# Stage seams of a diffusion-backbone step reworked, and one-hot gate tables written by VectorE alone

### What is the reference?

```python
def trunk_layer(x, mod, s0, latent, ln1_w, ln2_w, mix_w, peer_w):
    sh1, sc1, g1, sh2, sc2, g2 = jnp.split(mod, 6, axis=-1)
    h = rmsnorm(x, ln1_w) * (1 + sc1) + sh1
    mix, states = token_mixers(h, s0, latent, *mix_w)   # projection, conv, two bidirectional chunk scans, out projection
    x = x + g1 * mix
    h = rmsnorm(x, ln2_w) * (1 + sc2) + sh2
    x = x + g2 * peer(h, *peer_w)
    return x, states

def peer(h, wq, keys, u_tab, v_tab):                    # 16384 experts, 8 heads x top 16 of 128 x 128
    ...
    top, pos = lax.top_k(cand, PEER_TOPK)
    idx = jnp.take_along_axis(cand_idx, pos, axis=-1)
    g = jax.nn.softmax(top, axis=-1).astype(h.dtype)
    ...
        act = jax.nn.gelu(jnp.einsum('tkd,td->tk', u_tab[ix], hx))
        return jnp.einsum('tk,tkd->td', gx * act, v_tab[ix])
```

### What does the change do?

Seven places change. Front: the modulation vectors come from products with the two conditioning columns as weights and 256 matrix columns as data; the two rows are copied and turned into columns by small products. Projection: GpSimd's queue loads the second modulation's weights, and the last convolution store is issued after three token stores. Chunk terms: two segments of the first chunk run earlier, and the first mixer tile and the norm weights are loaded there. Hidden stage: in steps 0 to 59 VectorE subtracts `u_lo`, at eight places (`rest`) of each tile's choice; the first one-hot table is written with its gates by eight operations, without ScalarE; the first gates, hidden units and four value blocks of the output stage are loaded there. Outputs: squares and their sums go to ScalarE tile by tile, and the last tile is finished in halves.

```diff
 # front, TensorE
-                for v in range(2):
-                    for k in range(KD):
-                        mm = pe.matmul(g.ps[6 + j % 2][:, 2 * v:2 * v + 2], wm[j][:, k, v * P:(v + 1) * P], cs[:, k, :],
-                                       start=(k == 0), stop=(k == KD - 1), skip_group_check=True)
+                for k in range(KD):
+                    mm = pe.matmul(g.ps[6 + j % 2][0:2, 0:2 * P], cs[:, k, :], wm[j][:, k, :], start=(k == 0), stop=(k == KD - 1))
+                mm.then_inc(group_done, 1)
+            def columns(j):
+                pe.wait_ge(row_ready, j + 1)
...
+                for v in range(2):
+                    mm = pe.matmul(g.ps[j % 2][:, 2 * v:2 * v + 2], row[0:2, j % 2, v * P:(v + 1) * P], g.ident[0:2, 0:2], start=True, stop=True)
 # projection
+            def load_mod(n):
+                if n >= 2:
+                    pool.wait_ge(mod_done, 2 * (n - 1))
+                pool.dma_start(wm[n % 2][:], g.w_modT[n]).then_inc(wm_loaded[n % 2], 16)
...
+            store_conv(NB - 2, 0)
+            for t in range(NQ):
+                store_tile(0, t)
+            store_conv(NB - 1, 1)
 # chunk terms
+                if n == NT - 3:
+                    sp.wait_ge(out_stored[0], 48 * (n // 2))
+                    first = [[a] for a in g.mx_first[0:5]]
+                    mix_load(sp, g, 0, *first, [g.mx_loaded])
...
+                if n == 0:
+                    for q in (2, 3):
+                        segment(pe, g, q, g.ps[q], ORDER[0]).then_inc(seg_done, 1)
 # hidden stage, SyncE
+            def first_v():
+                for b in range(2):
+                    sp.wait_ge(g_stored[b], 16 * (CHUNKS // 2 + 1))
+                sp.dma_start(g.gt0[:], g.gates_d[:, :, 0:BL, :].rearrange("j p b t -> p j (b t)")).then_inc(g.ou_gates[0], 16)
+                sp.dma_start(g.ga0[0][:], g.s_d[0]).then_inc(g.ou_a[0], 16)
+                for k in range(BL):
+                    sp.dma_start(g.vw0[k][0][:], g.peer_v[:, k, :]).then_inc(g.ou_v[k], 16)
...
+                if e == NE - 3:
+                    first_v()
 # hidden stage, ScalarE
-            def put_gates(r, s):
-                act.wait_ge(hot_ready, r * 2 + 1)
-                for q in range(G):
-                    z = act.activation(one[s][:, q], one[s][:, q], ACT.Identity, scale=sel3[:, 2, r * G + q:r * G + q + 1])
-                z.then_inc(pair_ready, 1)
 # hidden stage, GpSimd
-                if e + 2 < H1 or H2 <= e + 2 < NE:
+                if H2 <= e + 2 < NE:
                     low(e + 2)
 # hidden stage, VectorE
+            def rest(t, i):
+                for e in range(2 + (H1 - 2) * (8 * t + i) // (8 * NT), 2 + (H1 - 2) * (8 * t + i + 1) // (8 * NT)):
+                    dve.wait_ge(u_hi_ready, e + 1)
+                    dve.tensor_tensor(u_lo[e % 2][:], uw[e % 2][:], f(u_hi[e % 2][:]), ALU.subtract).then_inc(u_lo_ready, 1)
...
-                for i, hot in enumerate((one[s], two[s])):
-                    z = dve.tensor_tensor(hot, numbers, sel3[:, i, r * G:(r + 1) * G].unsqueeze(2).broadcast_to([P, G, P]), ALU.is_equal)
-                    z.then_inc(hot_ready, 1)
+                for q in range(G):
+                    t = r * G + q
+                    z = dve.tensor_scalar(one[s][:, q], iota[:], sel3[:, 0, t:t + 1], sel3[:, 2, t:t + 1], ALU.is_equal, ALU.mult)
+                z.then_inc(hot_ready, 1)
+                z = dve.tensor_tensor(two[s], numbers, sel3[:, 1, r * G:(r + 1) * G].unsqueeze(2).broadcast_to([P, G, P]), ALU.is_equal)
+                z.then_inc(hot_ready, 1)
 # outputs, ScalarE
-            root(1)
-            root(2)
+            def sums(c, t, y):
+                act.wait_ge(sum_ready, c - 2)
+                act.activation(y, x[t], ACT.Square, scale=D ** -0.5, accum_out=ss[:, c:c + 1]).then_inc(squared, 1)
+                act.wait_ge(squared, c - 2)
+                act.activation(ss[:, c:c + 1], ss[:, c:c + 1], ACT.Sqrt, bias=eps).then_inc(root_done, 1)
```

More of the change, by code:

```diff
@@ L10 @@
+import math
 from contextlib import ExitStack
@@ L213, in _, with rows @@
             dve.wait_ge(small, 48)
+            def rows(k):
+                dve.wait_ge(group_done, k + 1)
+                dve.tensor_copy(row[:, k % 2], g.ps[6 + k % 2][0:2, 0:2 * P]).then_inc(row_ready, 1)
             def gains(k):
-                dve.wait_ge(group_done, k + 1)
-                own.link(dve.tensor_tensor(col[:, k], g.ps[6 + k % 2][:, 0:4].rearrange("p (v s) -> p v s", v=2), bcol[:, k], ALU.add))
+                dve.wait_ge(cols_done, k + 1)
+                own.link(dve.tensor_tensor(col[:, k], g.ps[k % 2][:, 0:4].rearrange("p (v s) -> p v s", v=2), bcol[:, k], ALU.add))
                 own.link(dve.scalar_tensor_tensor(g.gain[:, 0, k], col[:, k, 1], 1.0, lnc[:, k], ALU.add, ALU.mult))
@@ L225, in rest @@
                 dve.tensor_tensor(g.hT_lo[:, k, :], g.hT[:, k, :], f(g.p_hi[:, k, :]), ALU.subtract)
-            gains(0)
+            rows(0)
             for k in range(KD):
                 if k + 1 < KD:
-                    gains(k + 1)
-                rest(k)
+                    rows(k + 1)
+                gains(k)
+                if k:
+                    rest(k - 1)
+            rest(KD - 1)
         @block.tensor
@@ L258, in _ @@
             turn(8)
-            for j in range(1, KD):
+            vectors(1)
+            pe.wait_ge(copied, NT)
+            columns(0)
+            for j in range(2, KD):
                 vectors(j)
+                columns(j - 1)
+            columns(KD - 1)
 def twin(nc, ctx, name, shape):
@@ L745, in _ @@
                 t, s = ORDER[n], n % 2
-                for q in range(4):
-                    act.wait_ge(seg_done, 4 * n + q + 1)
+                for i, q in enumerate(range(4) if n else (2, 3, 0, 1)):
+                    act.wait_ge(seg_done, 4 * n + i + 1)
                     for h in range(4):
@@ L870, in _ @@
                 pe.wait_ge(qT_ready, n + 1)
-                for q in range(4):
+                for q in range(4 if n else 2):
                     if q == 2 and n:
@@ L907, in _, with mix_load @@
                 mm.then_inc(r_done, 1)
+def mix_load(sp, g, n, rec, cfr, qT, c_in, zg, loaded):
+    s, rows = n % 2, slice(n * P, (n + 1) * P)
+    for dst, src in ((rec[s][:], g.rec_d[rows, :]), (cfr[s][:], g.cfr_d[n]), (qT[s][:], g.q_d[n]),
+                     (c_in[s][:], g.xbc_d[6 * P:, :].rearrange("(c p) t -> p c t", p=P)[:, :, rows]),
+                     (zg[s][:, 0:W_], g.tok_d[rows, NDT:NDT + W_]), (zg[s][:, W_:], g.tok_d[rows, NDT + 4 * W_:NDT + 5 * W_])):
+        sp.dma_start(dst, src).then_inc(loaded[s], 16)
 def mix_tokens(nc, g):
@@ L919, in mix_tokens @@
         sem = lambda n: new_sem(nc, ctx, f"mx_{n}", sems)
-        rec, cfr, qT, c_in = pair("mxrec", [P, 3 * W_]), pair("mxcfr", [HD, W_]), pair("mxqT", [HD, HEADS, P]), pair("mxC", [P, 2, P])
-        zg, xt = pair("mxzg", [P, 2 * W_]), pair("mxx", [P, D])
+        first = g.mx_first
+        rec, cfr, qT, c_in, zg = ([a, sb(f"{n}1", shape)] for n, shape, a in (
+            ("mxrec", [P, 3 * W_], first[0]), ("mxcfr", [HD, W_], first[1]), ("mxqT", [HD, HEADS, P], first[2]),
+            ("mxC", [P, 2, P], first[3]), ("mxzg", [P, 2 * W_], first[4])))
+        xt = pair("mxx", [P, D])
         sf, sr = pair("sf", [P, W_]), pair("sr", [HD, HEADS, 2, HD])
@@ L948, in _ @@
         def _(sp):
[L949 to L954, removed]
             def load_x(n):
@@ L1374 @@
 RING1, RING2 = 8, 12
+BL = 4
 U1 = 128
@@ L1801, in outputs @@
         ms_ready, root_done, chain, fin, stored = (sem(n) for n in ("ms", "root", "chain", "fin", "st"))
+        sum_ready, squared, eps_in = sem("sum"), sem("sq"), sem("eps")
+        eps, last_eps = ss[:, 12:13], ss[:, 13:14]
+        HD_ = D // 2
         ctx.callback(clear_sems, nc, sems)
@@ L1814, in loads @@
                     sp.dma_start(vw[s][:], g.peer_v[:, one, :].rearrange("p o d -> p (o d)")).then_inc(v_loaded[s], 16)
-                    sp.dma_start(a[s][:], g.s_d[one, :, :].rearrange("o p t -> p (o t)")).then_inc(a_loaded[s], 16)
-            gates(0, 0)
-            loads(0, 0)
-            sp.wait_ge(v_loaded[1], 16)
+                    load_a(j * BL + k, s)
+            for k in range(1, BL):
+                load_a(k, k)
             gates(1, 1)
@@ L1826, in _ @@
                     loads(m * 2 + i, i)
-            for n in range(NT):
+            for n in range(NT - 1):
                 sp.wait_ge(fin, n + 1)
@@ L1830, in _ @@
                 sp.dma_start(g.y_all[t * P:(t + 1) * P, :], x[t]).then_inc(stored, 16)
-            sp.wait_ge(stored, 16 * NT)
+            for q in range(2):
+                sp.wait_ge(fin, NT + q)
+                cols = slice(q * HD_, (q + 1) * HD_)
+                sp.dma_start(g.y_all[(NT - 1) * P:, cols], x[NT - 1][:, cols]).then_inc(stored, 16)
+            sp.wait_ge(stored, 16 * (NT + 1))
         @block.scalar
@@ L1853, in _ @@
                 ready(NE - RING + s, s, NE // RING - 1)
```

(78 more changed lines are left out.)

98 lines of the change are left out of this document (56 added, 42 removed).

### What did one profiled run look like?

One profiled execution on the slowest core, in us unless ns is written; L12 is line 12 of the kernel. 1 busy time (PEld: TensorE's weight loads), 2 busy tenths in 40 slices (PEclk: granted clock), 3 DMA queues, 4 the chain that ended last, 5 costly groups with the idle time before them and its releaser, 6 DMA issues. The chain is left out here.

```text
span 3479.0 us, 50590 instructions
## 1 busy us (share of the span) xinstructions
PE 3309.6 (95%) x18014; PEld 3010.6 (87%) x18014; DVE 2695.8 (77%) x4867; ACT 1258.6 (36%) x2307; POOL 1407.5 (40%) x948
## 2 busy tenths in 40 slices
PE   7989989698899999998999999997999999999997
PEld 7989989554799999998999999997888888888886
DVE  4455337696577688988888888883899999999998
ACT  4222235243323222222777777772222222222221
POOL 0000012110111466766855555533465555565550
PEclk6999999899899999999999999998999999999999
DMA  4345334542111477776999999977999999999993
GB/s 164 124 135 179 119 109 147 185 141 79 54 37 37 141 257 271 259 265 216 372 367 346 349 347 347 346 293 283 327 376 359 369 375 359 370 368 365 364 366 153
DMA packets 377007, 880.30 MB, mean 253 GB/s; under 512 B 31808, under 2 KB 200272, under 8 KB 372656
## 3 DMA queue, kind: packets, MB, share of 16 engines
q1 hardware_dynamic: 255488, 396.29, 34.4%
q0 software_dynamic: 115312, 422.26, 32.4%
q10 hardware_dynamic: 6080, 60.30, 4.3%
HBM read 740.55 MB, written 138.18 MB: 253 GB/s over the span
## 5 line engine op out<-in xcount | busy, mean ns | idle before, releaser
L1864 POOL DMA_INDIRECT hT<-peer_v,hT x372 | 546.9, 1470 | 445.2 <-DVE hrow L1885 325.6
L1724 PE MATMUL ps<-h_hi,u_hi 128*128 128x384 f32 x2048 | 693.4, 339 | 7.7 <-PEq L95 7.7
L1724 PE MATMUL ps<-h_lo,u_hi 128*128 128x384 f32 x2048 | 685.4, 335 | 0.0
L1724 PE MATMUL ps<-h_hi,u_lo 128*128 128x384 f32 x2048 | 685.3, 335 | 0.0
L1987 PE MATMUL ps<-v_hi,a_hi 128*128 128x512 f32 x1536 | 599.1, 390 | 22.6 <-DVE ga_rest L1902 20.2
L1987 PE MATMUL ps<-vw_rest,a_hi 128*128 128x512 f32 x1536 | 598.6, 390 | 0.0
L1987 PE MATMUL ps<-v_hi,ga_rest 128*128 128x512 f32 x1536 | 598.5, 390 | 0.0
L1885 DVE SCALAR_TENSOR_TENSOR hrow<-hT,dots,hrow 128x1024 f32<-128x1024 f32 x372 | 457.4, 1286 | 0.0
L1724 PEld LDWEIGHTS ps<-h_hi,u_hi 128*128 128x128 f32 x2048 | 385.6, 188 | 7.9 <-issue 7.9
L1724 PEld LDWEIGHTS ps<-h_lo,u_hi 128*128 128x128 f32 x2048 | 385.6, 188 | 0.0
L1724 PEld LDWEIGHTS ps<-h_hi,u_lo 128*128 128x128 f32 x2048 | 385.0, 188 | 0.0
(11 more groups left out here) (358 smaller groups left out, 5793.7 us busy)
## 6 DMA issues: line engine op xcount, KB each, us to landing
uw<-u_T SPq DMA_DIRECT2D x128, 512.0 KB
vw<-peer_v SPq DMA_DIRECT2D x128, 512.0 KB, 11.4
s_d<-so SPq DMA_DIRECT2D x256, 192.0 KB
gates_d<-big ACTq DMA_DIRECT2D x24, 2048.0 KB
gt<-gates_d SPq DMA_DIRECT2D x32, 1536.0 KB
ga<-s_d SPq DMA_DIRECT2D x128, 384.0 KB
wmr<-w_modT SPq DMA_DIRECT2D x32, 512.0 KB, 4.2
tok_d<-st SPq DMA_DIRECT2D x54, 216.0 KB, 4.2
```

What stands on the lines that cost most here:

```text
L1724: mm = pe.matmul(g.ps[4 + 2 * s + b][:, 0:HALF], u[s][:, k, :], h[:, k, b * HALF:(b + 1) * HALF], start=(k == 0 and i == 0), stop=(k == KD ...
L1864: pool.indirect_dma_start(rows[n % NU], None, g.v_rows, bass.IndirectOffsetOnAxis(ap=g.pick[m % GT][:, m // GT:m // GT + 1], axis=0)).then ...
```

### How fast was the old version?

| | |
|---|---|
| time, median of 3 runs | 3489.09 us (3481.14 to 3490.67) |
| profiled execution, its own time | 3480.71 us |
| span in the trace | 3479.0 us |
| TensorE busy | 3309.6 us (95%) |
| VectorE busy | 2695.8 us (77%) |
| ScalarE busy | 1258.6 us (36%) |
| GpSimd busy | 1407.5 us (40%) |
| HBM traffic over the span | 253 GB/s |

### Did it help?

New time over old: 0.9884, so faster.

The changed kernel takes 3445.22 us (median, 3443.68 to 3448.66) against 3486.03 us for the kernel before in the same series; the ratio is 0.9884, 95% interval 0.9867 to 0.9902. In a later series the same two kernels gave 3450.05 and 3478.79 us, ratio 0.9917 (0.9901 to 0.9934). The two profiled executions differ by 32.0 us of span (3479.0 and 3447.0 us), and this is what the traces can account for.

| stretch, up to the first product of the next | before, us | after, us | difference |
|---|---|---|---|
| front | 86.4 | 70.2 | -16.2 |
| projection and convolution | 387.3 | 387.5 | +0.2 |
| chunk terms | 178.8 | 171.8 | -7.0 |
| mixing | 232.9 | 234.6 | +1.7 |
| score lists | 251.3 | 251.9 | +0.6 |

The account below looks back on a forecast made before the run. The prediction took TensorE to bound the kernel, losing time between stages: 3489 us, less 67 us of savings, plus 24 us for moves onto VectorE, gives 3446 us, 8 times in 10 between 3410 and 3488 us.

Parts of the forecast that it names:

- 67 us of gain: Whole kernel: the savings expected where TensorE loses time between stages, together about 67 us.
- 24 us of cost: Hidden stage: the charge for two moves of work onto VectorE, 10 us and 14 us.
- the seams between the stages: Stage boundaries: what TensorE loses lies there, and most of the change works there; about 67 us less.
- the front: Modulation products before the projection: 64 products in place of 256, 18 us less, provided that the clock rises.
- The gap before the output products: Start of the gated output: the 19.0 us wait becomes the gate product and splits alone, 14 us less.
- The mixer: First mixer tiles: two load waits of 24.8 us; the first load starts a stage earlier, 16 us taken back.
- the smaller seams: Projection and scan: smaller losses between stages, which may give 14 us.
- The tail: Behind TensorE's last product: 14.9 us lose 5 us, since sums of squares go to ScalarE.
- lockstep: First part of the hidden stage: 58 subtractions move onto busy VectorE; some stalls are likely, charged at 10 us.
- this relief: First part of the hidden stage: GpSimd, freed of its subtractions, may speed VectorE; no size was given.
- The one-hot tables: Gate stage: eight narrow VectorE operations replace one of 1.222 us; they should overlap somewhat, charged at 14 us.
- The bound of eight times 346 ns: Gate stage: eight narrow operations take up to 2.77 us, 149 us over 96 groups, against 101.2 us of VectorE idle.

### Why was the prediction right, and where its terms were not?

The time of 3446 us, the direction and the range held. That the time came within 1 us is luck: the sum had errors on both sides, with 67 us of gain and 24 us of cost, a net of 43 us. The traces show 33 us of gain outside the hidden steps and 1 us of cost within them, a net of 32 us, and the medians are 41 us apart in one series and 29 us in another.

**The main cause is the seams between the stages, and the largest is the front.** Computing the modulation with the two conditioning columns as weights brought the projection's first product forward by 16.2 us (18 us were forecast). With the old front alone put back the kernel took 3468.15 us instead of 3450.05 us on the same chip, 18.1 us more. The forecast named two reasons, 64 products in place of 256 and a higher clock. The first compares unlike counts: the code had 128 products and now has 64 and 16 small ones, and the trace records two instructions for each, 256 and 160. Only the clock is borne out: at a granted clock of 0.90 a group of 16 old products took 4.07 us, a group of the new form takes 4.07 us at 1.00, and an old group at 0.50 takes 6.83 us. The Trainium skill, page "TensorE: Matmul & The Clock Gate", Part 1, says that the chip sets this clock by how busy TensorE has been. The trace does not agree for the old form: its products kept TensorE busy for all of 45.9 us, and the clock stayed at the lower level of 1.2 GHz. The last seven groups took 45.1 us before (from 35.4 to 80.5 us) and 29.6 us after (from 32.5 to 62.0 us), 15.5 us less; they began 2.9 us earlier, and 2.2 us are given back before the projection, where TensorE now waits 8.2 us and not 6.0 us.

**The gap before the output products** shrank from 19.4 to 11.4 us, where a gain of 14 us was forecast. The forecast held that only the gate product and the splits would be left of the wait; this step failed. These take 3.9 us, but the hidden stage has still to end, and the output stage's first operation on VectorE starts 7.5 us after the last hidden product does (2381.86 against 2374.3 us). In the kernel before, the new stage's first request came 3.7 us after it (2397.40 against 2393.75 us): asking for the loads two steps early held up the last stores, so that the last copies of hidden units came 3.2 us late. With these loads asked for at the stage's end, the copies were on time, but the loads came later and the gap was 3.8 us longer.

**The mixer and the smaller seams were the largest wrong terms.** Of the mixer's two waits for loads, 24.8 us together, 16 us were to be won, and 14 us at smaller seams. Chunk terms and mixing together gained 5.3 us, the projection nothing. Only the first wait, 12.9 us, was in the change's reach: the first tile's load had landed, but its products then waited 6.4 us for the stage to begin, and 6.4 or 6.5 us in every other trace of a kernel with this load. The second tile waited 14.4 us, after 11.9 us before, because 4096 KB of output weights were asked for 1 us ahead of its loads. ScalarE asks for them once the first tile has landed, so loading that tile early pulled them forward; before the change they were asked for behind four of the second tile's six loads (652.47 after 652.27 us). With these weights asked for later the wait fell to 3.6 us and the stage became only 3.1 us shorter: TensorE then waited 5.2 us for VectorE in front of the next products, and ran at a granted clock of 0.50 where it had 0.75. A wait was taken for its worth. What the smaller seams gave is not settled: the chunk terms took 178.8 us in the one trace before and 171.8 to 175.8 us in nine traces with the new order, and no run puts the first tile's load or the new order back by itself.

**The tail**, from the start of the last product to the end, shrank from 15.3 to 10.2 us, in every trace after the change, and 5 us were forecast. No run puts the old tail back by itself, so its cause is read from the trace alone.

**The first part of the hidden stage** was charged with 10 us for lockstep, in which TensorE waits for VectorE's subtractions. It got 2.5 us shorter, 3.6 us with the turn behind it. The 58 subtractions cost VectorE 71.0 us, but its busy time in the stretch fell from 435.9 to 416.1 us: GpSimd's subtractions of 2.56 us each had stretched its other work. With the subtractions back on GpSimd a dot product of a gathered row took 1.39 us in the mean instead of 1.22 us, and the way from the first hidden to the first one-hot product 4.6 us more (516.4 and 511.8 us). The prediction had named this relief and given it no number, and had charged stalls that came to 1.4 us of TensorE's time; that was the failed step. The Trainium skill, page "SBUF — State Buffer", section "SBUF: two separate sides", says that VectorE with two SBUF inputs and GpSimd take one shared port pair in turns; the trace agrees, with 1.39 against 1.22 us.

**The one-hot tables** were charged with 14 us and cost 3 to 5 us. The bound of eight times 346 ns was too high: the operations take 367 ns each but start every 258 ns, so 89 us came to VectorE, less than the 101.2 us in which it had waited for TensorE. The forecast had seen the overlap but had only a bound for its size. With the pass back on ScalarE the stretch took 699.7 us; it takes 702.2 to 704.0 us with narrow operations, and the difference lies in its first 50 us: TensorE waits 2.2 us there for a low part that VectorE subtracts behind its tables (0.5 us with ScalarE's pass), and the granted clock is 0.92 and not 0.97. So this part of the change, by itself, is a small loss; the gain comes from the rest.

Single executions of one kernel differ by up to 11 us (3449.03 to 3459.99 us), and the projection and convolution took between 382.8 and 389.7 us in traces of kernels that have the same instructions there. This is why the lengths of stretches decide here, and why a difference of 3 us in a stretch of which there is one trace before counts for little.

### What carries over to other kernels?

Price a wait on the critical engine by what would hold the same products next, not by its length: 10.3 us won at one product were 3.1 us for the stage. Before a load is moved forward, look at what else it sets off: here one early load pulled 4096 KB ahead of the next tile, and another held up the last stores. Work can be moved onto an engine that is 84% busy if its idle time is spent waiting for the bottleneck, and it can even win if it takes an engine with a shared memory path out of its way; look at the durations of that engine's other operations before and after. Where a tensor stage is slow at full occupancy, look at the granted clock first and turn the product so that the long side streams.

### What did the hardware show that was not expected?

The granted clock fell to 0.50 and stayed there while TensorE was busy without a pause on products of 128x128 weights with two columns of data (45.9 of 45.9 us), and also when a product with 256 columns followed each of them (55.4 of 55.4 us). With products of 256 columns and two columns of weights, and only the small products that turn the rows between them, it was 1.00 for 20.8 us.
